# An eight-core fp32 decoder-layer kernel: token tiles asked for ahead of the modulation panels, with loads, fillers and copies of later stages moved

## The diff under test

In the key phase the token tile of feature tile k+1 is asked for ahead of panel k+1, right after the weights of feature tile k. At the start, the broadcast of the second stream's silu row moves behind the first panel. In the state phase GpSimd's three gate2 tiles 5, 6 and 7 no longer go out together behind load 14: tile 5 goes ahead of load 13 once the first gram is taken, tiles 6 and 7 ahead of load 14 after the third and the fourth. Half of one gate projection (`E_GATE + 1`) is put ahead of the last state part. The copies of the four state banks to `c_prompt` are split between VectorE and ScalarE, each waited for where it is used. One projection (`E_ML`) goes ahead of `ml_scores(1)`. VectorE does four late modulation halves sooner, and fewer between the merges.

```diff
@@ -296,7 +296,7 @@
             return ctx.enter_context(nc.semaphore(name))
 
...
-                 "own_rdy row_a row_d prep_rdy prep_cols prep_r prep_g turn_rdy turn_cp wd_add wd_exp kw_rdy em_exp nb_rdy nb_cp g_rdy gs_rdy u_rdy cp_rdy "
+                 "own_rdy row_a row_d prep_rdy prep_cols prep_r prep_g turn_rdy turn_cp wd_add wd_exp kw_rdy em_exp nb_rdy nb_cp g_rdy gs_rdy u_rdy cp_rdy cq_rdy "
...
                  "ms_rdy mp_rdy nu_rdy nm_rdy ns_rdy e_done c_done var_rdy sd_rdy hn_rdy ht_rdy ht_cp yb_rdy mg_rdy r_rdy sq_rdy acc_rdy st_rdy ln_mc ln_cc ln_v ln_s ln_t h2_rdy h2s_rdy h2t_rdy "
...
@@ -370,8 +370,9 @@
                 if k == 0:
                     sp.dma_start(xh[:, 0, 0:J0 * P], io["x"][:, 0, 0:J0 * P]).then_inc(x_in[0], 16)
                     sp.dma_start(xh[:, 0, J0 * P:], io["x"][:, 0, J0 * P:]).then_inc(S["late_in"], 16)
-                else:
-                    sp.dma_start(xh[:, k, :], io["x"][:, k, :]).then_inc(x_in[k], 16)
+                if k + 1 < KT:
+                    sp.dma_start(xh[:, k + 1, :], io["x"][:, k + 1, :]).then_inc(x_in[k + 1], 16)
+                if k:
                     wait(sp, S["shd_used"], k - 4)
                     sp.dma_start(shift_tile(k - 1), io["w_adaT"][k - 1]).then_inc(sh_in[(k - 1) % 4], 16)
             sp.wait_ge(S["shd_used"], KT - 4)
@@ -427,12 +428,16 @@
                 pool.dma_start(late_panel(n), io["w_adaT"][5 * KT + n]).then_inc(g2_in[late_group(n)[0]], 16)
 
             for q in range(N_ADA):
-                ada_load(q)
-                if q == 14:
+                if q == 13:
                     pool.wait_ge(S["row_d"], 2)
                     pool.wait_ge(S["prep_rdy"], 1)
-                    for n in range(5, KT):
+                    pool.wait_ge(S["gs_rdy"], 1)
+                    gate2_load(5)
+                if q == 14:
+                    for n in (6, 7):
+                        pool.wait_ge(S["gs_rdy"], n - 3)
                         gate2_load(n)
+                ada_load(q)
                 if q == 19:
                     pool.wait_ge(S["ml_ops"], 1)
                     pool.wait_ge(S["gs_rdy"], KT)
@@ -466,15 +471,17 @@
             mm = nc.tensor.matmul
             tr = nc.tensor.transpose
 
-            def own(e):
+            def own(e, ks=None):
 
                 rhs, kts = {0: (xh, KT), 1: (ya, KT), 2: (yb, KT), 3: (mg, KT), 4: (h2, KT), 5: (act, FT)}[
                     sum(e >= b for b in (E_PA, E_PB, E_OUT, E_UP, E_DOWN))]
                 first = e * KT if e < E_DOWN else E_DOWN * KT + (e - E_DOWN) * FT
 
-                wait(pe, own_free[e % 2], e // 2)
+                ks = range(kts) if ks is None else ks
+                if ks[0] == 0:
+                    wait(pe, own_free[e % 2], e // 2)
                 out = own_bank(e)
-                for k in range(kts):
+                for k in ks:
                     s, col = own_slot(first + k)
                     if col == 0:
                         pe.wait_ge(ring_in[s % NS], landed[s])
@@ -495,7 +502,8 @@
                     last = mm(out, ring[:, s % NS, col:col + P], x, start=(k == 0), stop=(k == kts - 1))
                     if e >= E_DOWN and col == SLOT_W - P and k < kts - 1:
                         last.then_inc(S["ring_used"], 1)
-                last.then_inc(S["own_rdy"], 1)
+                if ks[-1] == kts - 1:
+                    last.then_inc(S["own_rdy"], 1)
 
 
             def ada_panel(k):
@@ -524,14 +532,13 @@
                 for _ in range(n):
                     mm(ps[:, 1, 0:P], one1[:, :], one1[:, :], start=True, stop=True)
 
-            constant(9)
+            constant(12)
             silu_rows(0)
-            silu_rows(1)
             pe.wait_ge(S["scp_rdy"], 1)
             ada_panel(0)
             pe.wait_ge(S["sel_in"], 16)
             ada_turn(0)
-            constant(5)
+            silu_rows(1)
             for k in range(KT):
                 pe.wait_ge(S["hh_rdy"], k + 1)
                 pe.wait_ge(S["wkl_rdy"], k + 1)
@@ -682,6 +689,7 @@
                     state_part(f - 1)
 
             own(E_GATE)
+            own(E_GATE + 1, range(4))
             state_part(KT - 1)
             pe.wait_ge(S["gs_rdy"], KT)
             pe.wait_ge(S["nb_cp"], 1)
@@ -693,6 +701,8 @@
             def att_scores(m):
 
                 b = 2 + 2 * (m % 2)
+                if m == 1:
+                    pe.wait_ge(S["cp_rdy"], 2)
                 wait(pe, S["s_used"], m - 1)
                 if m < KT:
                     for g in range(2):
@@ -746,7 +756,7 @@
                 mm(ps[0:NMK, b, MAIN:MAIN + 136], kTx[:, h, :], qb[:, h, :], start=True, stop=True, skip_group_check=True).then_inc(S["ms_rdy"], 1)
 
 
-            own(E_GATE + 1)
+            own(E_GATE + 1, range(4, KT))
             pe.wait_ge(S["cp_rdy"], 1)
             e = E_GATE + 2
             for u in range(KT + 3):
@@ -759,6 +769,9 @@
                 if u <= KT + 1:
                     own(e)
                     if u:
+                        if u == 1:
+                            pe.wait_ge(S["cp_rdy"], 2)
+                            pe.wait_ge(S["cq_rdy"], 1)
                         att_turn(u - 1)
                     own(e + 1)
                     e += 2
@@ -800,9 +813,12 @@
                 mm(ps[:, 4 + h, 0:DV + 1], kwP[:, h * P:(h + 1) * P], vx[:, h, :], start=False, stop=True).then_inc(S["cn_rdy"], 1)
 
             for h in range(HB):
+                if h == 0:
+                    own(E_ML)
                 if h < HB - 1:
                     ml_scores(h + 1)
-                own(E_ML + h)
+                if h:
+                    own(E_ML + h)
                 ml_values(h)
             assert E_ML + HB == E_PA + 2
             ml_misc()
@@ -1102,6 +1118,9 @@
                     A(pT[0:32, m % 2, 512:640], ps[0:32, 7, 0:P], ACT.Copy).then_inc(S["pt_rdy"], 1)
 
             gate_take(E_GATE)
+            a.wait_ge(S["u_rdy"], 1)
+            A(CP[:, 2, 0:DV], ps[:, 6, 0:DV], ACT.Copy)
+            A(CP[:, 3, 0:DV], ps[:, 7, 0:DV], ACT.Copy).then_inc(S["cq_rdy"], 1)
             gate_take(E_GATE + 1)
             e = E_GATE + 2
             for u in range(KT + 3):
@@ -1239,9 +1258,6 @@
             V.tensor_scalar(bada1[:, :], small[:, C_BADA + KT:C_BADA + 2 * KT], 1.0, None, ALU.add)
             V.tensor_scalar(nsink[:, :], small[:, C_SINK:C_SINK + HA + 1], -1.0, None, ALU.mult)
             drain()
-            for i in range(2, 4):
-                dve.wait_ge(S["sb_rdy"], i + 1)
-                V.tensor_copy(sbc[:, 1, i % 2 * 512:i % 2 * 512 + 512], ps[:, 4 + i, :]).then_inc(S["sb_cp"], 1)
 
             def shift_dot(i, s):
 
@@ -1269,6 +1285,9 @@
                 V.tensor_tensor(wk_lo[:, k % 2, :], wk[:, k, :], wk_hi[:, k % 2, :], ALU.subtract).then_inc(S["wkl_rdy"], 1)
 
             ada_mod(0)
+            for i in range(2, 4):
+                dve.wait_ge(S["sb_rdy"], i + 1)
+                V.tensor_copy(sbc[:, 1, i % 2 * 512:i % 2 * 512 + 512], ps[:, 4 + i, :]).then_inc(S["sb_cp"], 1)
             for k in range(KT):
                 dve.wait_ge(S["h_rdy"], k + 1)
                 V.tensor_tensor(h_lo[:, k % 2, :], xh[:, k, 0:JT * P], h_hi[:, k % 2, :], ALU.subtract).then_inc(S["hl_rdy"], 1)
@@ -1452,10 +1471,9 @@
                     V.tensor_scalar(wkc[0:NMK, 1, :], wdx[:, :, MAIN - 1], KB_SCALE, None, ALU.mult)
                     V.tensor_scalar(wkc[0:NMK, 2, :], wdx[:, :, NO - 1], KB_SCALE, None, ALU.mult)
             dve.wait_ge(S["u_rdy"], 1)
-            for h in range(HB):
-                V.tensor_copy(CP[:, h, 0:DV], ps[:, (2, 5, 6, 7)[h], 0:DV])
             V.tensor_copy(CP[:, :, DV], ps[:, 3, 0:HB])
-            dve.drain().then_inc(S["cp_rdy"], 1)
+            V.tensor_copy(CP[:, 0, 0:DV], ps[:, 2, 0:DV]).then_inc(S["cp_rdy"], 1)
+            V.tensor_copy(CP[:, 1, 0:DV], ps[:, 5, 0:DV]).then_inc(S["cp_rdy"], 1)
 
             V.tensor_copy(dec[:, :, 0], gq[:, :, MAIN - 1])
             V.tensor_copy(dec[:, :, 1], gq[:, :, NO - 1])
@@ -1527,6 +1545,9 @@
                     att_norm(u)
                 else:
                     ada_half()
+                if u == KT + 1:
+                    for _ in range(4):
+                        ada_half()
                 if u == 3:
 
                     V.memset(kwP[:, :], 0.0)
@@ -1602,8 +1623,10 @@
             for i, (h, b) in enumerate(SAMPLE_BANKS):
                 dve.wait_ge(S["ns_rdy"], i + 1)
                 V.scalar_tensor_tensor(CS[:, h, :], CS[:, h, :], dec[:, h, 1:2], ps[:, b, 0:DV + 1], ALU.mult, ALU.add).then_inc(S["c_done"], 1)
-            while count["half"] < 2 * N_ADA - 2:
+            while count["half"] < 2 * N_ADA:
                 ada_half()
+            gate2_half(0, 0)
+            gate2_half(0, 1)
             drain()
             dve.wait_ge(S["sg_rdy"], 3)
             for m in range(KT):
@@ -1621,10 +1644,8 @@
                 V.tensor_tensor(mtmp[:, :], own_bank(e), gt[:, 2, m, :], ALU.mult).then_inc(own_free[e % 2], 1)
```

(6 more changed lines are left out.)

## What the kernel has to compute

```
mod = silu(c) @ w_ada + b_ada                  # shift1, scale1, gate1, shift2, scale2, gate2; one row per stream
h = x*(1+scale1) + shift1
qA, kA, vA, qB, kB, vB, iB, fB, oB, gateA, gateB = split(h @ w_in)
ya = sliding_window_attention(qA, kA, vA)      # 16 query heads, 2 key heads, sinks, ALiBi
hm, C, n, m = mlstm(qB, kB, vB, iB, fB)        # 4 heads, matrix state C (256 x 128) per head
yb = sigmoid(oB) * head_norm(hm)
merged = sigmoid(gateA)*(ya @ w_proj_a) + sigmoid(gateB)*(yb @ w_proj_b)
x = layer_norm(ALPHA*x + gate1*(merged @ w_out))
h = x*(1+scale2) + shift2
a, g = split(causal_conv3(h @ w_up + b_up))
x = layer_norm(ALPHA*x + gate2*((a*gelu(g)) @ w_down))
```

## The kernel as it stood

| what | before |
|---|---|
| measured, median of 3 (range) | 459.9 us (459.59 to 460.03) |
| the profiled execution's own time | 459.2 us |
| its span on the slowest core, core 4 | 457.3 us |
| spans of cores 0 to 7 | 454.4, 456.1, 456.4, 453.6, 457.3, 455.4, 455.5, 453.4 us |
| TensorE busy, core 4 | 437.4 us (96%) |
| VectorE, ScalarE, GpSimd busy | 334.5 (73%), 163.2 (36%), 43.0 us (9%) |
| mean granted TensorE clock, core 4 | 0.985 of full speed (0.986 to 0.992 on the others) |
| TensorE idle ahead of L659 (first multiply of a state part), cores 0 to 7 | 1.3, 5.5, 4.6, 1.7, 5.1, 3.1, 6.3, 1.2 us |
| TensorE idle ahead of L506 (panels) for a panel's DMA, cores 0 to 7 | 5.8, 0.9, none, 6.0, 1.1, 4.0, 4.8, 5.3 us |

### Profiler output for the unedited kernel

The page is one execution under the profiler, slowest core; times in us unless marked ns, Lnnn a source line. Parts: engine busy times, 40 slices in busy tenths (PEclk is TensorE's granted clock), DMA queues, the critical chain, the costliest instruction groups (busy, mean ns, idle before and its releaser), DMA issues.

```text
span 457.3 us, 8795 instructions; the slowest of 8 cores (453.4 to 457.3 us)
## 1 busy us (share of the span) xinstructions
PE 437.4 (96%) x3284; PEld 390.4 (85%) x3284; DVE 334.5 (73%) x806; ACT 163.2 (36%) x422; POOL 43.0 (9%) x153
## 2 busy tenths in 40 slices
PE   8999999999999997999999999999999999999990
PEld 5777758988997886988889889999899999999990
DVE  4587777889787784787885779886887777786424
ACT  2556566333665442233342512002522222230012
POOL 0000010000010010000010010000332222230000
PEclk9999999999999999999999999999999999999995
DMA  7999999555895576796669769998378998889802
GB/s 194 282 312 337 320 332 329 213 198 161 262 316 165 212 255 195 229 315 238 229 216 312 256 218 309 335 308 305 107 277 292 302 306 292 283 283 307 281 2 48
DMA packets 26054, 115.87 MB, mean 253 GB/s; under 512 B 3270, under 2 KB 7032, under 8 KB 17308
## 3 DMA queue, kind: packets, MB, share of 16 engines
q1 hardware_dynamic: 20484, 96.83, 64.4%
q0 software_dynamic: 4656, 16.87, 11.5%
q10 hardware_dynamic: 872, 1.62, 1.0%
HBM read 113.11 MB, written 2.20 MB: 252 GB/s over the span
## 4 chain that ended last, share of the span: by engine, by line
PE 76%; DVE 8%; DMA 8%; DVEq 3%; ACT 2%; issue 1%; SPq 0%; ACTq 0%
PE ps L495 51%; DMA ada_panel<-in_w_ada 5%; DVEq L1219 2%; DMA w_ring<-in_w_v 2%; PE ps L593 2%; PE ps L677 2%; PE ps L678 2%; PE ps L679 2%; PE ps L519 1%; PE ps L547 1%; PE ps L700 1%; PE ps L729 1%; DVE ada_prod L1297 1%; PE ps L548 1%; PE ps L714 1%
## 5 line engine op out<-in xcount | busy, mean ns | idle before, releaser
L495 PE MATMUL ps<-x_then_h,w_ring 128*128 128x136 f32 (+2 forms) x736 | 99.7, 292 | 0.0
L495 PEld LDWEIGHTS ps<-x_then_h,w_ring 128*128 128x128 f32 x736 | 92.0, 189 | 7.1 <-issue 4.0
L495 PE MATMUL ps<-h,w_ring 128*128 128x136 f32 x672 | 78.1, 279 | 0.3 <-ACT u_rows L1189 0.3
L495 PEld LDWEIGHTS ps<-h,w_ring 128*128 128x128 f32 x672 | 77.9, 190 | 0.5 <-ACT u_rows L1189 0.5
L1297 DVE CUSTOM_DVE_ANT_0 ada_prod<-ada_ring,silu_bc 128x1024 f32<-128x1024 f32 x48 | 58.6, 1220 | 6.3 <-DMA ada_ring<-in_w_adaT 4.0
L495 PE MATMUL ps<-ffn_act,w_ring 128*128 128x134 f32 x352 | 40.5, 277 | 0.0
L495 PEld LDWEIGHTS ps<-ffn_act,w_ring 128*128 128x128 f32 x352 | 40.4, 189 | 0.0
L1189 ACT ACTIVATE u_rows<-ps,ffn_consts 128x136 f32<-128x136 f32 x44 | 16.3, 373 | 59.1 <-PE ps L495 57.2
L424 POOL DMA_DIRECT2D ada_ring<-in_w_adaT x24 | 12.9, 536 | 252.4 <-DVEq L1301 191.6
L1164 ACT ACTIVATE squares<-residual 128x136 f32<-128x136 f32 (+1 forms) x16 | 5.1, 316 | 64.3 <-DVEq L1639 64.3
L547 PE MATMUL ps<-w_key_hi,h_hi 128*128 128x512 f32 x56 | 23.4, 418 | 0.0
(11 more groups left out here) (368 smaller groups left out, 782.0 us busy)
## 6 DMA issues: line engine op xcount, KB each, us to landing
w_ring<-in_w_own SPq DMA_DIRECT2D x68, 1024.0 KB, 6.6
ada_ring<-in_w_adaT POOLq DMA_DIRECT2D x24, 512.0 KB, 7.7
ada_panel<-in_w_ada SPq DMA_DIRECT2D x8, 512.0 KB, 9.5
w_ring<-in_w_v SPq DMA_DIRECT2D x8, 512.0 KB, 7.1
x_then_h<-in_x SPq DMA_DIRECT2D x7, 528.0 KB, 12.4
w_ring<-in_x_tok SPq DMA_DIRECT2D x8, 448.0 KB, 5.5
shift_k<-in_w_adaT SPq DMA_DIRECT2D x4, 512.0 KB, 12.7
ada_panel<-in_w_adaT SPq DMA_DIRECT2D x4, 512.0 KB, 12.5
```

Of the source, the lines that this page charges most:

```text
L495: last = mm(out, ring[:, s % NS, col:col + P], x, start=(k == 0), stop=(k == kts - 1))
```

## Measured

Run time stayed within half a per cent, up by 0.4%.

| | before | after |
|---|---|---|
| time, median | 459.8 us (19 executions, two of them at 484 and 485 us) | 461.2 us (19 executions) |
| ratio after to before | | 1.004 (95% interval 1.0027 to 1.0053): slower by 0.4% |
| span of the profiled execution, slowest core | 457.3 us (core 4) | 461.0 us (core 0) |
| mean span of the eight cores, same execution | 455.3 us | 456.5 us |

A forecast was written before the change was run, and what follows sets the result against it. The prediction took TensorE to bound the kernel, except where loads hold it up. Its terms: 459.9 - 3.7 (spread loads) + 1.3 (key phase) - 0.8 (merges) - 0.6 (fillers) = 456.1 us, range 453.0 to 459.2.

The forecast's parts named there:

- sentence on the other side: Whole kernel: ring slot still late, panels cost their whole 1.65 us, four early halves wait for tiles; about 461.5 us, slower 0.10.
- The gain between the merges: Between the merges: four VectorE halves fewer remove 0.41 us idle at 295 to 300 us and as much behind, 0.8 us.
- The spread loads: State phase: gate2 loads leave the burst beside TensorE's ring slot; 4.1 us back on core 4, 3.7 on the slowest core.
- The key phase: Key phase, DMA full: a token tile ahead of each panel makes it land 1.65 us later; charged 1.3 us.
- The fillers: Projection work ahead of the last state part and of ml_scores(1): perhaps 0.6 us gained.

## Afterwards

### Why the prediction was wrong

**The main cause.** The change makes VectorE do four more modulation halves in a row after the last attention tile. The last of them needs a tile that may be asked for only when its ring slot is free. On core 0 that was at 245.6 us, the tile landed at 256.6 us, and VectorE stood still for 4.2 us (1.5 to 4.7 us on the eight cores), with the last attention output and the mLSTM weights behind it in its program. TensorE waited for both, and on six of the eight cores part of its next matmuls ran at half the clock. With the halves put back alone the stage between the first mLSTM score matmul and the gathered misc values took 22.7 us instead of 27.2, and the kernel 457.8 instead of 461.2 us, which is also less than the 459.8 of the kernel before (459.7 in one execution beside it). With as many halves, but on tiles long landed, the stage took 22.6 us: it is the wait, not the work. With the halves alone moved in the kernel before it took 27.1 to 31.3 us on the four cores that ran at full clock.

**The step that failed.** The prediction booked the moved halves only as a gain, 0.8 us between the merges, and their price only in its sentence on the other side, together with a late ring slot and dearer panels, at 461.5 us. That sentence named the right mechanism ("the four early VectorE halves wait for their tiles") but gave the whole bundle a chance of 0.10, though two of its three parts weren't needed. The trace of the kernel before showed what this part would do. On core 4 the next tile was asked for at 244.3 us, just after VectorE freed a slot; the last line is of that load alone (timeline of GpSimd, waits, and the view of the tile `ada_ring` from 244 to 245 us):

```profile
244.32 0.53 POOL L424 DMA_DIRECT2D ada_ring<-in_w_adaT  x1 [8.66 <-DVEq L1301]
...
DVE y_att L1518 <- PE ps L733: 5.8, 1, 5.8
...
DMA to landing us min/median/max: 12.6/12.6/12.6
```

VectorE takes 1.3 us for a half, so four halves more, started at 246.7 us, reach that tile at about 252 us, when TensorE has the attention output. The page's median of 7.7 us for such a load would have it landed just then. This load took 12.6 us, to 256.9, and 8.4 to 12.6 us on the eight cores: it stood behind three gate2 tiles asked for at 234 us and beside the weight ring, at a DMA share of 0.94 to 1.02 from 243 to 255 us. VectorE's 5.8 us of idle time looked like free room. It was room for work, not for a tile that isn't there.

**The gain between the merges: right in sign, undersized.** Moving four of VectorE's halves away from the merges was to remove 0.41 us of TensorE's idle time at 295 to 300 us and as much behind it, 0.8 us in all; the stretch fell by 1.9 (47.3 to 45.5 us). Core 0 from 285 to 304 us, before and after:

```profile
285.00:304.00 19.00, 18.13 (x150) 17.49 (x149) 16.39 (x50) 0.63 (x2) 0.00 (x0) 1.00 1.01 309
285.00:304.00 19.00, 19.00 (x167) 19.00 (x166) 16.48 (x42) 2.23 (x7) 0.00 (x0) 1.00 0.86 277
```

The prediction went by the matmul column, which is 0.87 us short of the 19 us before. The weight-load column beside it is 1.5 us short, nearer to what was gained, and the changed kernel has neither. That the matmuls' modelled ends hid the difference is likely, but not shown.

**The spread loads: right, a little less than forecast.** Asking for the gate2 tiles one by one was to save 3.7 us on the slowest core. With the burst put back alone the kernel took 464.1 and 464.3 us, so they save 3.0 there, and 1.6 in the mean of the eight cores. The Trainium skill says in DMA: Bandwidth & Descriptors, section Issuing engines are not separate DMA queues, that DMAs of all issuing engines run on the same 16 DMA engines; the trace agrees, as the 512 KB value half of a ring slot, in SyncE's queue, took 11.62 us to land beside a burst of four loads of GpSimd, and the same half 5.23 us where the loads are spread. What was not foreseen is that gate2 tile 6 and load 13 of GpSimd can meet at an earlier slot: in the profile after, the state phase was 57.6 and 58.2 us on two cores, against 53.8 to 55.2 on the others.

**The key phase: right in sign, the size less sure.** The prediction charged 1.3 us for a panel that lands a token tile's length later in a full queue. The shift matmuls behind the phase start 1.2 us later in the profile, and with the loads' order put back alone they start at 63.9 us instead of 65.2 to 65.4. A later kernel with the halves and the order put back had 64.8 us; the kernel before with only the halves moved, where the panel comes first too, had 64.6 beside it, and nothing with the token tile first ran there. Over all eight profiles, the four with the token tile first lie at 65.0 to 65.4 us and the four with the panel first at 63.9 to 64.8, on average 0.95 us apart. So the sign is shown, and the size lies near 1 us.

**The fillers: no gain shown.** The half projection ahead of the last state part and the projection ahead of the second score matmul were booked with 0.6 us. The attention stage lost exactly the 0.9 us of half a projection that moved ahead of it. Where VectorE is on time, the one ahead of the second score matmul leaves 10.2 us between the first score matmul and the first weighted values, against 10.4 before; where VectorE is late it doesn't help, since VectorE's next work is 1.8 us behind the attention output and only one short matmul group is left to cover it: every core waits 1.1 to 1.7 us there.

**The clock.** The prediction had no clock term in this stage. On core 0 the granted clock was 0.50 from 261 to 264 us, the lower level of 1.2 GHz, after 4.2 us of idle time in the nine before; two matmuls took 0.85 us there and 0.43 later. The Trainium skill, TensorE: Matmul & The Clock Gate, section Part 1: The HAM clock gate, names an idle state of 1.2 GHz and a busy one of 2.4; the 0.50 and 1.00 here agree. From the first weighted values to the misc values the kernel before took 12.4 us. The changed one took 12.5 on the two cores whose clock stayed full and 14.1 to 14.9 on the six others, so of the stage's 4.4 us some 2.9 lie ahead of the first weighted values, and 1.5 behind them go with the low clock.

Together, mean of eight cores: +1.2 (key phase) +0.0 (state phase, in which 0.9 us of moved projection hides as much gain) -0.9 (attention) +4.4 (mLSTM) -1.9 (merges) = +2.8 us at TensorE's last matmuls. The stretch behind the last sums was 1.6 us shorter (13.0 to 11.4 us), a term that the prediction doesn't have and whose cause no run shows; the mean span so grew by 1.2 us, in an execution 1.7 us above the median. The medians differ by 1.4 us.

### What to carry to other kernels

Before work of an in-order engine is moved into its idle time, read when each of its inputs lands, not only how long the engine idles: a tile asked for when its slot is freed comes one queue length later, and all that stands behind the load in the program waits too. Read the landing time of that very load, not the median of its kind: here 12.6 against 7.7 us. Where such room is to be filled, fill it with work on tiles that have landed. A pessimistic rival should be priced part by part: one cheap part that needs nothing else can be likelier than the bundle.

### What was not expected of the hardware

A 512 KB tile asked for in GpSimd's queue took 11 us to land while the core's DMA share was 1.00 at 324 GB/s, which would move those bytes in 1.6 us: nearly all of the landing time is the queue ahead and beside it. And the end of the key phase, which the full DMA sets, varies by up to 5 us between cores of one execution (62.8 to 65.8 us with the order of loads put back, 63.0 to 68.0 with the burst put back), so a difference of 1 us there needs all eight cores and several kernels.
